# A fifth couple of row blocks by seven products in the wide pairs of FFN down

## What was changed

In each wide pair a fifth couple goes through seven products, made of the two blocks of hidden unit 3, half 0; only six row blocks remain plain. The couples stand at slots 0, 4, 6, 10, 12 of a group's first wide pair and 0, 4, 8, 12, 14 of its second; in the second a couple is therefore the last work of the pair. The activation sums of the fifth couple lie where the setup tables of the rotary embedding were, the two sets of weight-difference tiles alternate over both pairs, and the instructions on ScalarE and VectorE are put in order by slots in twos.

```diff
-SEVEN_AT = (0, PAIRS, RING, RING + PAIRS)
-SEVEN_UNIT = ((1, 0), (1, 1), (2, 0), (2, 1))
-K_ORDER = (4, 5, 0, 1, 6, 7, 2, 3, 8, 9, 12, 13, 10, 11, 14, 15)
+SEVEN_AT = ((0, 4, 6, 10, 12), (0, 4, 8, 12, 14))
+COUPLES = len(SEVEN_AT[0])
+SEVEN_UNIT = ((1, 0), (1, 1), (2, 0), (2, 1), (3, 0))
+PLAIN_K = (0, 1, 2, 3, 14, 15)
...
+def t_buffer(q, n):
+
+    return (q * COUPLES + n) % 2
...
+    r_top = region(4 * CH)
     r_s = ((r_qkv + 36 * CH, r_qkv + 40 * CH), (r_qkv + 44 * CH, r_xg), (r_xg + 4 * CH, r_post),
-           (r_post + 4 * CH, r_post + 8 * CH))
+           (r_post + 4 * CH, r_post + 8 * CH), (r_post + 12 * CH, r_top))
...
-                    pe.wait_ge(lo_made, (hu + i // PAIRS) * PAIRS + 2 + RAW)
+                    pe.wait_ge(lo_made, (hu + i // PAIRS) * PAIRS + i % PAIRS + 2 + RAW)
...
+                def wide_lo(g, q, begin):
+
+                    for i in range(begin, SLOTS, 2):
+                        if i in SEVEN_AT[q]:
+                            weight_sums(g, q, SEVEN_AT[q].index(i))
+                        two_lo(g, q, i)
+                        if i in SEVEN_AT[q]:
+                            sums_lo(g, q, SEVEN_AT[q].index(i))
...
                 def wide_pair(g, q, first, last=False):
 
-                    hu = hu0 + HU_F + g * HU_GROUP + 2 * CHUNKS + PAIR_HALVES * q
-                    seven_lo(g, q, 2, hu + 2, 0)
-                    seven_lo(g, q, 3, hu + 3, 1)
-                    nxt = hu + PAIR_HALVES
+                    nxt = hu0 + HU_F + g * HU_GROUP + 2 * CHUNKS + PAIR_HALVES * (q + 1)
+                    wide_lo(g, q, (6, 4)[q])
                     if q == 0 and not last:
-                        weight_sums(g, 1, 0, nxt)
-                        split_lo(nxt, 0, (0, 1))
+                        weight_sums(g, 1, 0)
+                        two_lo(g, 1, 0)
                         sums_lo(g, 1, 0)
                         shared_sums(g)
-                        split_lo(nxt, 0, (2, 3))
+                        two_lo(g, 1, 2)
                         wide_sums(g, q, first)
-                        seven_lo(g, 1, 1, nxt + 1, 1)
...
                     else:
-                        split_lo(nxt, 0)
+                        split_lo(nxt, 0, (0, 1))
                         wide_sums(g, q, first)
+                        split_lo(nxt, 0, (2, 3))
                         split_lo(nxt + 1, 1)
...
                     def last_unit():
                         u = CHUNKS - 1
-                        nxt = hu + u * 2 + 2
-                        seven_lo(g, 0, 0, nxt, 0)
+                        weight_sums(g, 0, 0)
+                        two_lo(g, 0, 0)
+                        sums_lo(g, 0, 0)
+                        two_lo(g, 0, 2)
                         s_rest(g, 3)
...
-                        weight_sums(g, 0, 1, nxt + 1)
+                        weight_sums(g, 0, 1)
                         f_stands(g, u, 0)
+                        s_sums(g, 4)
                         turned_lo(g, u, 0)
-                        split_lo(nxt + 1, 1, (0, 1))
+                        two_lo(g, 0, 4)
                         turned_sum(g, u, 1)
-                        split_lo(nxt + 1, 1, (2, 3))
                         f_stands(g, u, 1)
                         turned_lo(g, u, 1)
+                        s_rest(g, 4)
                         sums_lo(g, 0, 1)
```

More of the change, by code:

```diff
@@ L137, with k_order @@
 WIDE_LAYER = 2 * FF_GROUPS - 1
-SEVEN_AT = (0, PAIRS, RING, RING + PAIRS)
-SEVEN_UNIT = ((1, 0), (1, 1), (2, 0), (2, 1))
-K_ORDER = (4, 5, 0, 1, 6, 7, 2, 3, 8, 9, 12, 13, 10, 11, 14, 15)
+SEVEN_AT = ((0, 4, 6, 10, 12), (0, 4, 8, 12, 14))
+COUPLES = len(SEVEN_AT[0])
+SEVEN_UNIT = ((1, 0), (1, 1), (2, 0), (2, 1), (3, 0))
+PLAIN_K = (0, 1, 2, 3, 14, 15)
 SHARED = 4
+def k_order(q):
+    plain, order = iter(PLAIN_K), []
+    for i in range(0, SLOTS, 2):
+        if i in SEVEN_AT[q]:
+            u, b = SEVEN_UNIT[SEVEN_AT[q].index(i)]
+            order += [4 * u + 2 * b, 4 * u + 2 * b + 1]
+        else:
+            order += [next(plain), next(plain)]
+    return order
+K_ORDER = (k_order(0), k_order(1))
+def t_buffer(q, n):
+    return (q * COUPLES + n) % 2
 def pair_at(g, q):
@@ L151, in seven_no @@
 def seven_no(l, g, q, n):
-    return ((l * WIDE_LAYER) + g * 2 + q) * len(SEVEN_AT) + n
+    return ((l * WIDE_LAYER) + g * 2 + q) * COUPLES + n
 def shared_done(l, g):
@@ L163, in turned_no, with wide_done @@
     return l * (8 * FF_GROUPS - 2) + g * 8 + u * 2 + b - 2
-def wide_done(l, g, q):
-    return l * WIDE_LAYER + g * 2 + q + 1
+def wide_done(l, g):
+    return l * FF_GROUPS + g + 1
 def trunc_bits(v, bits):
@@ L284, in build @@
     warm = own("warm", [P, 1])
[L286 to L289, removed]
+    rt = [at(f"rt{n}", [P, T, ROPE // 2], F32, r_top + 4 * n * T * ROPE // 2) for n in range(6)]
+    rt_i = at("rt_i", [P, T, ROPE // 2], I32, r_top + 4 * 6 * T * ROPE // 2)
+    freq = at("freq", [P, ROPE // 2], F32, r_top + 4 * 7 * T * ROPE // 2)
+    pos_f = at("pos_f", [P, T], F32, r_top + 4 * 7 * T * ROPE // 2 + 2 * ROPE)
     acc_pair = [nc.alloc_psum_tensor(f"acc_pair{t}", [P, 2, CH], F32) for t in range(T)]
@@ L429, in load_post_row, with load_wide @@
                 sp.dma_start(post_row[:, :], src).then_inc(post_row_loaded, 16)
-            def load_wide(l, g, j, hu):
+            def load_wide(l, g, q, hu):
+                j = pair_at(g, q)
                 for i in range(SLOTS):
@@ L436, in load_wide @@
                     sp.wait_ge(lo_made, (hu + i // PAIRS) * PAIRS + p + 1)
-                    src = w_down[ld(l, 1), ld(g * D + K_ORDER[i] * P, P), ld(j * 2 * CH, 2 * CH)]
+                    src = w_down[ld(l, 1), ld(g * D + K_ORDER[q][i] * P, P), ld(j * 2 * CH, 2 * CH)]
                     sp.dma_start(raw[:, p, :], src.rearrange("a p c -> p (a c)")
@@ L444, in load_group @@
                     load_unit(w_up, l, 0, g * D + u * CH, hu + u * 2)
-                load_wide(l, g, pair_at(g, 0), hu + 2 * CHUNKS)
+                load_wide(l, g, 0, hu + 2 * CHUNKS)
                 if not last:
-                    load_wide(l, g, pair_at(g, 1), hu + 2 * CHUNKS + PAIR_HALVES)
+                    load_wide(l, g, 1, hu + 2 * CHUNKS + PAIR_HALVES)
                     return
@@ L880, in seven @@
                 def seven(g, q, n, hu, result):
-                    i = SEVEN_AT[n]
+                    i = SEVEN_AT[q][n]
                     no, s0, s1 = seven_no(l, g, q, n), i % RING, i % RING + 1
-                    k0, k1 = K_ORDER[i], K_ORDER[i + 1]
+                    k0, k1 = K_ORDER[q][i], K_ORDER[q][i + 1]
                     first = n == 0
-                    begin, end = first and (q == 1 or g == 0), n == len(SEVEN_AT) - 1 and q == 0
+                    begin, end = first and (q == 1 or g == 0), n == COUPLES - 1 and q == 0
+                    closing = i == SLOTS - 2
                     left, right = c_cols(0), c_cols(1)
@@ L889, in seven @@
                     sh, sl = s_hi[n], s_lo[n]
-                    th, tl = t_hi[n % 2], t_lo[n % 2]
+                    th, tl = t_hi[t_buffer(q, n)], t_lo[t_buffer(q, n)]
                     if q == 0:
                         pe.wait_ge(flo_made, l * 32 + g * 8 + k1 // 2 + 1)
-                        pe.wait_ge(s_lo_made, (l * FF_GROUPS + g) * len(SEVEN_AT) + n + 1)
+                        pe.wait_ge(s_lo_made, (l * FF_GROUPS + g) * COUPLES + n + 1)
                     if first and q == 1:
                         pe.wait_ge(shared_free, shared_done(l, g))
-                    pe.wait_ge(lo_made, (hu + i // PAIRS) * PAIRS + 2 + RAW)
+                    pe.wait_ge(lo_made, (hu + i // PAIRS) * PAIRS + i % PAIRS + 2 + RAW)
                     three(ssa_bank[:, :], sh[:, 2, :], sl[:, 2, :], w_hi[:, s0, right],
@@ L912, in seven @@
                         bank_free(0, 0, q, result)
-                    three(acc_pair[0][:, 0, :], f_hi[:, k1, early], f_lo[:, k1, early],
-                          w_hi[:, s1, left], w_lo[:, s1, left], first, False)
+                    mm = three(acc_pair[0][:, 0, :], f_hi[:, k1, early], f_lo[:, k1, early],
+                               w_hi[:, s1, left], w_lo[:, s1, left], first, closing)
+                    if closing:
+                        mm.then_inc(acc_done, 2)
                     if first:
@@ L917, in seven @@
                     three(acc_pair[0][:, 1, :], sh[:, 3, :], sl[:, 3, :], w_hi[:, s1, right],
-                          w_lo[:, s1, right], first, False).then_inc(w_used, 1)
+                          w_lo[:, s1, right], first, closing).then_inc(w_used, 1)
                     if first:
@@ L923, in seven @@
                     three(acc_pair[1][:, 0, :], f_hi[:, k1, late], f_lo[:, k1, late],
-                          th[:, 2, :], tl[:, 2, :], first, False).then_inc(t_used, 1)
+                          th[:, 2, :], tl[:, 2, :], first, closing).then_inc(t_used, 1)
                 def down_wide(g, q, hu, result):
```

(92 more changed lines are left out.)

## What the kernel has to compute

```python
def hybrid_layer(x, ...):                       # x: (1, 256, 2048); DEPTH = 2 layers
    ...                                         # attention and pooling mix
    x = x + rms_norm(mixed, g_mix_post)
    f = jnp.square(jax.nn.relu(rms_norm(x, g_ffn_pre) @ w_up)) @ w_down   # 2048 -> 8192 -> 2048
    return x + rms_norm(f, g_ffn_post)
```

## Baseline

| what | value |
| --- | --- |
| time, median of 3 | 1889.64 us (1889.15 to 1889.72) |
| the profiled execution's own time | 1889.38 us |
| its span in the trace | 1887.3 us |
| TensorE busy | 1874.9 us (99%) |
| VectorE busy | 1497.9 us (79%) |
| ScalarE busy | 1111.4 us (59%) |
| DMA moved | 390.92 MB, mean 207 GB/s |
| chain of work that ended last | TensorE 95%, VectorE 3%, issue 1% |

### Profiler output for the unedited kernel

One profiled execution on the slowest core, in us unless ns is written; L12 is line 12 of the kernel. 1 busy time (PEld: TensorE's weight loads), 2 busy tenths in 40 slices (PEclk: granted clock), 3 DMA queues, 4 the chain that ended last, 5 costly groups with the idle time before them and its releaser, 6 DMA issues.

```text
span 1887.3 us, 27369 instructions
## 1 busy us (share of the span) xinstructions
PE 1874.9 (99%) x9950; PEld 1672.1 (89%) x9950; DVE 1497.9 (79%) x1885; ACT 1111.4 (59%) x1485; POOL 118.5 (6%) x166
## 2 busy tenths in 40 slices
PE   9999999999999999999999999999999999999998
PEld 7988988988988998898888888889889889989987
DVE  6886657898699689788877757678977996897886
ACT  6455656855665565566554556568556655645662
POOL 3920010000000000000000000100000000000000
PEclk9999999999999999999999999999999999999999
DMA  8665366757566666767576554586676666567673
GB/s 290 201 221 181 112 201 226 236 182 255 189 198 216 214 198 195 236 202 241 210 234 225 187 168 134 170 275 194 197 236 207 195 212 221 183 207 235 221 257 124
DMA packets 170068, 390.92 MB, mean 207 GB/s; under 512 B 12161, under 2 KB 14321, under 8 KB 168433
## 3 DMA queue, kind: packets, MB, share of 16 engines
q1 hardware_dynamic: 167904, 377.58, 61.8%
q10 hardware_dynamic: 2064, 12.08, 1.7%
HBM read 382.53 MB, written 7.08 MB: 206 GB/s over the span
## 4 chain that ended last, share of the span: by engine, by line
PE 95%; DVE 3%; issue 1%; ACT 0%; DMA 0%; POOL 0%; DVEq 0%; POOLq 0%; ACTq 0%
PE acc_pair L573 25%; PE acc_pair L578 13%; PE acc_pair L539 8%; PE acc_pair L540 8%; PE acc_pair L541 8%; PE acc_pair L874 7%; PE acc_pair L873 7%; PE acc_pair L872 7%; DVE w_lo L1445 1%; PE t_bank L874 1%; PE t_bank L873 1%; PE t_bank L872 1%; PE o_bank L791 1%; DVE h_both L1501 1%; PE ssa_bank L872 1%
## 5 line engine op out<-in xcount | busy, mean ns | idle before, releaser
L995 ACT CAST w_hi<-raw 128x1024 fp32r<-128x1024 f32 x687 | 703.6, 1048 | 476.4 <-DVE raw L1998 190.7
L1445 DVE TENSOR_TENSOR w_lo<-raw,w_hi 128x1024 fp32r<-128x1024 f32 x687 | 827.4, 1232 | 169.0 <-ACT w_hi L995 161.8
L573 PE MATMUL acc_pair<-h_both,w_hi 128*128 128x512 f32 x2176 | 560.3, 380 | 0.2
L573 PEld LDWEIGHTS acc_pair<-h_both,w_hi 128*128 128x128 f32 x2176 | 371.4, 190 | 30.4 <-issue 0.5
L578 PEld LDWEIGHTS acc_pair<-h_both,w_lo 128*128 128x128 f32 x2176 | 327.4, 190 | 29.2
L578 PE MATMUL acc_pair<-h_both,w_lo 128*128 128x256 f32 x2176 | 330.5, 274 | 0.0
L872 PE MATMUL acc_pair<-w_hi,f_hi 128*128 128x512 f32 x504 | 191.0, 379 | 0.0
L873 PE MATMUL acc_pair<-w_lo,f_hi 128*128 128x512 f32 x504 | 191.0, 379 | 0.0
L874 PE MATMUL acc_pair<-w_hi,f_lo 128*128 128x512 f32 x504 | 191.0, 379 | 0.0
L539 PE MATMUL acc_pair<-w_hi,h_both 128*128 128x512 f32 x444 | 170.4, 384 | 1.8 <-DVE w_lo L1445 1.6
L540 PE MATMUL acc_pair<-w_lo,h_both 128*128 128x512 f32 x444 | 168.3, 379 | 0.0
(11 more groups left out here) (252 smaller groups left out, 2293.8 us busy)
## 6 DMA issues: line engine op xcount, KB each, us to landing
raw<-in_w_up SPq DMA_DIRECT2D x256, 512.0 KB, 4.4
raw<-in_w_down SPq DMA_DIRECT2D x240, 512.0 KB, 5.0
raw<-in_w_in SPq DMA_DIRECT2D x128, 512.0 KB, 4.7
raw<-in_w_out SPq DMA_DIRECT2D x64, 512.0 KB, 5.3
raw_side<-in_w_down SPq DMA_DIRECT2D x16, 512.0 KB, 7.0
x_kept<-x ACTq DMA_DIRECT2D x4, 1024.0 KB, 6.2
x<-x_kept ACTq DMA_DIRECT2D x4, 1024.0 KB, 6.1
x<-in_x SPq DMA_DIRECT2D x8, 256.0 KB, 7.5
```

The lines of the kernel that those rows point to most:

```text
L573: pe.matmul(acc_pair[b][:, m, :], w_hi[:, slot, col:col + P], x_both.rearrange("p s (a n) -> p s n a", a=2), start=(slot, k) == (0, 0), st ...
L995: act.copy(w_hi[:, half * PAIRS + p, :], raw[:, p, :]).then_inc(hi_made, 1)
L1445: dve.tensor_tensor(w_lo[:, slot, :], src[:, p, :], w_hi[:, slot, :].bitcast(F32), ALU.subtract).then_inc(lo_made, 1)
```

## Measured

Slower: a run takes 2.6% more time than it did.

The kernel became slower: 1939.42 us (median of 4 runs, 1937.29 to 1940.25) against 1889.42 us before, a ratio of 1.0263 (95% interval 1.0245 to 1.0281), 50.0 us. The direction was as forecast, the size not: the range ended at 1916 us.

What follows compares the result with a forecast made beforehand. It took TensorE as busiest, VectorE close behind. Six groups losing 2.9 us net each (17 us), less about 0.6 us won in each of two last groups, gave 16 us slower, taken as 14: 1903 us, range 1886 to 1916.

Steps and rivals of the forecast that it cites:

- The gain, three matmuls fewer per pair, 9.1 us in 14 pairs: On TensorE's path, each wide pair loses three matmuls of 0.216 us, 0.65 us; the 14 pairs lose 9.1 us.
- VectorE as the close second that turns the change into a loss: Mid wide pair, VectorE is busy 19.45 of 20.00 us, so added work makes TensorE wait; slower had chance 0.70.
- the 10 us of added work per group: On VectorE, a group of two pairs gains 10 us of work where hardly any idle time is left.
- the first extra couple and the activation sums delay VectorE there by 5.8 us, perhaps 4.6 if short waits are filled: At the second pair's last couple, VectorE runs 5.8 us later, perhaps 4.6, against a slack of 3.8 us.
- its own terms, 4.2 and 1.7 us: VectorE's added work: about 4.2 us per new couple, about 1.7 us per group for activation sums and a pass.
- The place of the wait, the second pair's end: There TensorE waits some 4 us for the fifth couple's weights, ready near 615 but wanted at 611.
- a late bank sum: Behind VectorE's queue after the second pair, bank sums start the next unit near 620.4 instead of 617.50, 2.9 us lost.
- the slack of the second pair's last couple alone, 3.8 us: Before the change, its low weights were done at about 604.0 and TensorE took it at 607.79: 3.8 us.
- The last group of each layer, with one wide pair, as a small winner (0.6 us): The two last groups, with one wide pair, win about 0.6 us each.

Runs made afterwards that it cites:

- the kernel whose border wait was split in two: Against the changed kernel, all work whole: shared-bank sums kept ahead of the second pair's first couple, and the last unit's VectorE order changed; 1930.86 us, ratio 1.0213.

## Looking back

### Why the prediction had the direction right, and the mechanism and the size wrong

**The main cause** of the 50 us is the place in VectorE's queue to which the change moved the split of slots 6 and 7 of each group's first pair: from ahead of the last FFN-up unit's activation, where it filled VectorE's wait for ScalarE, to behind it. With the couple at slot 6 nearly free on VectorE (its weight differences made for 32 of 512 columns) but split in the late place the kernel took 1933.08 us; in the early place, by means of small tiles of its own, 1894.65 us: 38.4 us for the place. With the fifth couples made nearly free as well it took 1885.46 us: 9.2 us for their work. Two caveats: the kernel with the early place makes 8 columns of differences where the other makes 32, and TensorE reads other tiles for that couple; and ScalarE's high parts of slots 6 and 7 and the low part of that couple's differences move along with the split, so the place is shown for all of these together. With two sets of difference tiles the complete couple would have to wait there: it shares its set with the couple at slot 0, whose last product from them TensorE began at 550.32. A complete kernel with the early split, or with slots 6 and 7 left plain, was not tried.

**Why a late split is never made good.** Four raw slots feed VectorE, and a slot is loaded anew only when it has been split; with three couples of each group nearly free, two such loads had both landed 5.6 us after the second split. A late split of slots 6 and 7 makes 10 and 11 late, and so on to the border between the two pairs. In that kernel VectorE was busy for only 14.58 of 20 us, waiting mostly for loads, and the time was still 1932.57 us. VectorE's head start at slot 12, 6.6 us before the change, was 0.15 us after it. From the end of slot 12's split VectorE needs about 13 us more until the sums of the shared banks are kept (576.32 to 589.42), with one reload, one couple and the four copies; before the change it was 13.4 us (562.35 to 575.77). TensorE comes to the second pair 9.7 us after it begins slot 12. A head start of 6.6 us covered the difference; without it the difference is about the 2.8 to 3.4 us that TensorE waited at the borders.

**The gain, three matmuls fewer per pair, 9.1 us in 14 pairs: right as a saving of TensorE's work.** A couple takes 4.53 us at every slot where nothing waits. With nearly all of the lateness taken away the first pair took 38.20 us instead of 38.85. Of the 9.1 us, 5.2 arrived in the whole kernel's time (1885.46 against 1890.64): short stalls behind the border kept part of the rest (9.95 to 10.18 us for a step of 9.7).

**VectorE as the close second that turns the change into a loss: right in direction, wrong in mechanism.** I said that the 10 us of added work per group would exhaust VectorE's slack, summed that work and came to 14 us of loss (1903 us). With the fifth couples' work nearly gone in both pairs the kernel still took 1934.14 us, so with the late split in place this work made about a tenth of the loss. The step that failed is "the first extra couple and the activation sums delay VectorE there by 5.8 us, perhaps 4.6 if short waits are filled": it counted durations and not positions, and put the change of order at nothing. Of the 9.5 us by which VectorE's head start at slot 6 of the first pair fell (9.7 to 0.15 us), the order made the larger part: with that couple nearly free in both, it was 1.2 us in the late place and 7.3 us in the early one. The diff showed it: in the last unit the split of the second two slots left the place between the second half's sum and the wait for the activation. That the direction came out right was therefore partly luck: most of the loss came from a cause that the sum did not hold. The sum itself had two small slips that do not carry the error: its own terms, 4.2 and 1.7 us, make 5.9 us and not 5.8, and at the second pair's last couple TensorE was 0.65 us ahead and not 1.3, as that pair's own saving comes only with that couple.

**The place of the wait, the second pair's end: wrong.** There I expected TensorE to wait some 4 us per group for the last couple, and then for a late bank sum. The waits were 1.2 us and 1.5 us in all groups together, and with the second pair's fifth couple nearly free the time did not fall (1939.47 us). I had taken the slack of the second pair's last couple alone, 3.8 us. At the border between the pairs the sums of the shared banks must be kept before the first product of the second pair; that slack was 2.9 us before, and it comes earlier. The forecast wait does show once the main cause is gone: with slots 6 and 7 split early and the fifth couples' work whole, 5.3 of the 7.1 us that TensorE still waited for VectorE in the pairs fell on the second pairs' ends, and the kernel took 4.0 us more than before (1894.65 against 1890.64). Slot 6's own work is missing there, so what a complete kernel would lose is not shown.

**The last group of each layer, with one wide pair, as a small winner (0.6 us): wrong.** Its pair has the same late split, and TensorE waited 3.25 and 3.31 us behind it for the bank sums.

**What I had no term for: the clock.** TensorE waited at eight borders behind a first pair. After six of these waits the granted clock was 0.50, 1.2 GHz, and the step from the second pair's first couple to its next, where a second pair follows, took 11.45 to 11.51 us; after the two others the clock stayed at 1.00 and it took 10.17 and 10.18 us, so one slow stretch cost about 1.3 us. The Trainium skill, "TensorE: Matmul & The Clock Gate", section "HAM oscillation — how this bites in real kernels", tells of a kernel whose waits for data put TensorE back to the slow clock again and again; the trace agrees here for those six waits, with 0.50 behind them, and not for the two others.

### What to carry to other kernels

When an instruction changes its kind (a plain block becomes part of a couple), ask what waits it used to fill where it stood, and compare the two queue orders line by line before adding up durations. In this chain with a ring of four buffers, lateness at the ring's entrance was kept: making the consumer faster later on only turned its work into waiting for reloads. Read the slack at every point where the engines meet (here the couple, the kept sums, the bank sums), and take the smallest and earliest one.

### What the runs showed of the hardware

A wait of about 3 us in an otherwise full TensorE stream could cost more than its length: the granted clock went to 0.50 after six waits of 2.77 to 3.42 us, but not after waits of 3.28 and 3.38 us, so length alone did not decide it. With the couple at slot 6 nearly free in the late place, it stayed at 1.00 after one wait of 3.20 us and fell to 0.51 after another of 3.20 us. In the kernel whose border wait was split in two (1.64 and 1.37 us, a couple's matmuls between) the mean clock was 0.997 against 0.993, and the loss was only 8.6 us smaller.
